# Decode states read unsplit in four bands of output rows, with a woven first group and diagonal blocks

## The diff under test

Five edits are made together.

1. *States unsplit.* `s_hi`, `s_lo`, ACT's `state_hi` and DVE's `state_lo` go. `q_seq` holds 32 query columns in plain float32. `seq_read` does eight float32 matmuls of 128 columns: quarter n of the state's columns goes to output partitions 32n to 32n+31. `last_chunk` writes two halves of 256 columns to partitions 0 to 47 and 64 to 111. ACT then copies the bank in six pieces in place of one, and reads `o2T` back in eight pieces in place of four.
2. *Diagonal blocks.* For the distances up to 8, only the four 32 x 32 blocks on a chunk's diagonal are computed (`block_levels`), each to its own 32 partitions; DVE's masks and sums shrink to match.
3. *Woven first group.* Six feature blocks are transposed first; the other ten and the gate product stand between the units of dense group 0. Rows are normalised in halves. DVE makes all `x_lo`. POOL builds the masks ahead of the row scales, and loads `wa2h` before them. `wa1` is loaded after the first two weight units.
4. *Matmuls of ones.* 48 before the first transposes and 6 before those of the rows; nothing reads what they write.
5. *Factor in the down sum.* DVE multiplies by ALPHA in the first addition; POOL's multiplication goes.

```diff
+WARM_FIRST, WARM_NEXT = 48, 6
+GATE_AFTER = {1: range(0, 4), 2: range(4, 6), 3: range(6, 8), 4: range(8, 10), 5: range(10, 12), 6: range(12, KT)}
...
-                pe.wait_ge(s_lo_ready, NSEQ * h + i + 1)
-                for d in range(DT):
-                    nc.tensor.matmul(gbank[3][0:QW, :], q_parts[:, d, i, :], s_hi[:, i % 2, d, :],
-                                     start=(i == 0 and d == 0), stop=False)
-                for d in range(DT):
-                    last = nc.tensor.matmul(gbank[3][0:48, :], q_parts[:, d, i, 0:48], s_lo[:, i % 2, d, :],
-                                            start=False, stop=False)
-                last.then_inc(s_read, 1)
+                s = i % S0_SLOTS
+                pe.wait_ge(s0_landed[s], 16 * (len(range(s, NSEQ, S0_SLOTS)) * h + i // S0_SLOTS + 1))
+                for d in range(DT):
+                    for n in range(NB):
+                        nc.tensor.matmul(gbank[3][DEC * n:DEC * (n + 1), 0:P], q_seq[:, d, i, :],
+                                         S0[:, s, d, n * P:(n + 1) * P], start=(i == 0 and d == 0),
+                                         stop=(i == NSEQ - 1 and d == DT - 1))
...
+            def block_levels(h, c, entries, use, out):
+
+                pe.wait_ge(g_free[c], g_available(h, c, use))
+                for m, buf in enumerate(entries):
+                    for d in range(DT):
+                        for r in range(0, CHUNK, BLOCK):
+                            cols = slice(c * CHUNK + r, c * CHUNK + r + BLOCK)
+                            ks = QK[:, DT + d, cols] if buf is None else lev[:, buf, d, cols]
+                            qs = QK[:, d, cols] if buf is None else ks
+                            last = nc.tensor.matmul(out(m, r), ks, qs, start=(d == 0), stop=(d == DT - 1))
+                return last
...
-                nc.tensor.matmul(gbank[3][0:48, :], att[0:48, 2, 0:48], vtok[0:48, 2, :], start=False, stop=False)
+                for q in range(2):
+                    nc.tensor.matmul(out(q), att[0:48, 2, 64:64 + O2_W], vtok[0:48, 2, q * half:(q + 1) * half],
+                                     start=True, stop=False)
                 for d in range(DT):
-                    w = QW if d == DT - 1 else 48
-                    last = nc.tensor.matmul(gbank[3][0:w, :], q_dec[:, d * 48:d * 48 + w], S[:, d, :],
-                                            start=False, stop=(d == DT - 1))
+                    for q in range(2):
+                        last = nc.tensor.matmul(out(q), q_dec[:, d, :], S[:, d, q * half:(q + 1) * half],
+                                                start=False, stop=(d == DT - 1))
...
+            def start_step(unit):
+
+                for k in (UK * unit + X_LEAD, UK * unit + X_LEAD + 1):
+                    if k < KT:
+                        x_transposed(k)
+                for k in GATE_AFTER.get(unit, ()):
+                    gate_rank(k)
...
-            for k in range(NB):
-                pool.wait_ge(x1_ready[0], k + 1)
-                pool.wait_ge(x1_ready[1], k + 1)
-                x = mix[:, NB * k:NB * (k + 1), :]
-                nc.gpsimd.tensor_scalar(x, x, ALPHA, None, ALU.mult).then_inc(acc_ready, 1)
```

More of the change, by code:

```diff
@@ L53 @@
 CHUNK = 128
+BLOCK = 32
 CONV0 = META - (CW - 1)
@@ L454, in _ @@
                     if first is not None:
-                        load_group(HG * h + j, w_in, 0, first + h * GW)
+                        load_group(HG * h + j, w_in, 0, first + h * GW, load_wa1 if h == 0 and j == 0 else None)
                         continue
@@ L489, in _, with keep_clock @@
         def _(pe):
+            def keep_clock(count):
+                for _ in range(count):
+                    nc.tensor.matmul(gbank[2][:, 0:P], ones[:, :], ones[:, :], start=True, stop=True)
+            pe.wait_ge(ones_ready, 1)
+            keep_clock(WARM_FIRST)
             pe.wait_ge(ident_ready, 1)
@@ L524, in _, with x_transposed @@
-            last.then_inc(g_full[3], 1)
+            keep_clock(WARM_NEXT)
+            def x_transposed(k):
+                n = k % X_BANKS
+                if X_FIRST[n] + k // X_BANKS > 0:
+                    pe.wait_ge(g_free[n], X_FIRST[n] + k // X_BANKS)
+                for i, rows in enumerate([P, P, T - 2 * P]):
+                    if k == 0:
+                        pe.wait_ge(rows_ready[i], 1)
+                    if k == KT // 2:
+                        pe.wait_ge(rows_ready[i], 2)
+                    last = transpose(gbank[n][:, i * P:i * P + rows], xrow[0:rows, i, k * P:(k + 1) * P], rows)
+                last.then_inc(g_full[n], 1)
@@ new lines, in gate_rank @@
+            def gate_rank(kt):
+                if kt == 0:
+                    pe.wait_ge(wa1_split, 2)
+                pe.wait_ge(x_lo_ready, kt + 1)
+                high = (gbank[3][0:RANK, 0:T], wa1_parts[:, kt, 0:RANK], x_lo[:, kt, :])
+                both = (gbank[3][0:WA_W, 0:T], wa1_parts[:, kt, :], x_hi[:, kt, :])
+                if kt == 0:
+                    nc.tensor.matmul(*both, start=True, stop=False)
+                    nc.tensor.matmul(*high, start=False, stop=False)
+                else:
+                    nc.tensor.matmul(*high, start=False, stop=False)
+                    last = nc.tensor.matmul(*both, start=False, stop=(kt == KT - 1))
+                    if kt == KT - 1:
+                        last.then_inc(g_full[3], 1)
@@ L526, in level @@
+            def start_step(unit):
[4 more added lines that the diff above has]
+                    gate_rank(k)
+            for k in range(X_LEAD):
+                x_transposed(k)
             def level(h, k, c, c0, w, entries, use):
@@ L968, in head @@
                                       tailrow[2:18]).then_inc(tail_stored, 16)
-                        rows_back(h, 3, "o2T", 48, 0, 2 * CHUNK - META)
+                        act.wait_ge(g_full[3], g_filled(h, 3, "o2T"))
+                        for n in range(NB):
+                            gain = params[:, P_GN + n:P_GN + n + 1]
+                            rows = gbank[3][:, n * O2_W:(n + 1) * O2_W]
+                            nc.scalar.activation(onT[:, n, SEQ:N], rows[:, 0:DEC], ACT.Copy, scale=gain)
+                            last = nc.scalar.activation(onT[:, n, SEQ - META:SEQ], rows[:, DEC:O2_W], ACT.Copy, scale=gain)
+                        last.then_inc(g_free[3], 1)
             def group_splits(g, first):
```

292 lines of the change are left out of this document (142 added, 150 removed).

## The computation

```python
h = layer_norm(h, ln_in_w, ln_in_b)
proj = u @ w_in                       # 2048 -> conv parts, q, k, v, g, a1 (rank 16), two gates
gk = log_sigmoid(a1 @ w_a2 + b_a2) / 16
# per head (4 heads, dk 256, dv 512), chunk by chunk:
a = einsum('nhtd,nhsd,nhtsd->nhts', q, k, decay)             # decay = exp(b_t - b_s), s <= t
o = a @ v + (q * exp(b)) @ s                                 # s is the recurrent state, 256 x 512
s = exp(b_last) * s + (k * exp(b_last - b)).T @ v
m = sigmoid(ga) * cb * short_conv(cc * cx) + sigmoid(gb) * rms(o) * silu(g)
h = layer_norm(ALPHA * h + m @ w_o, ln1_w, ln1_b)
f = square(relu(h @ w1)) @ w2
h = layer_norm(ALPHA * h + f, ln2_w, ln2_b)
```

## Baseline

| | |
|---|---|
| Median of 3 runs | 1961.93 us (1959.26 to 1962.19) |
| The profiled execution's own time | 1964.6 us |
| Its span, first to last instruction | 1962.8 us |
| PE busy | 98% of the span |
| DVE, ACT, POOL busy | 56%, 42%, 19% |
| Mean granted TensorE clock | 0.995 |
| HBM traffic | 167 GB/s over the span |

### Profiler output for the unedited kernel

How to read it: one execution, slowest core, us unless ns; L and a number is a source line. 1 busy time by engine, 2 the same in 40 slices (tenths; PEclk the granted TensorE clock), 3 DMA queues, 4 the chain that set the end, 5 groups by cost and what they waited for, 6 DMA issues and landing times.

```text
span 1962.8 us, 33540 instructions
## 1 busy us (share of the span) xinstructions
PE 1929.1 (98%) x14212; PEld 1863.3 (95%) x14212; DVE 1089.5 (56%) x1198; ACT 821.5 (42%) x1049; POOL 364.3 (19%) x423
## 2 busy tenths in 40 slices
PE   6999999999999999999999999999999999999997
PEld 4999889998899988999889999999999999999996
DVE  5556555565555655556565795444544454445555
ACT  5534445344453444534453363333433333333331
POOL 4250211402114121141200042000100010001400
PEclk9999999999999999999999999999999999999998
DMA  5645675456654566544655446555555555555552
GB/s 173 186 133 165 194 226 160 132 160 210 220 154 142 156 208 214 161 143 148 221 165 173 149 148 187 168 165 169 164 170 163 162 170 171 163 167 166 169 155 80
DMA packets 176204, 330.19 MB, mean 168 GB/s; under 512 B 11060, under 2 KB 29792, under 8 KB 175880
## 3 DMA queue, kind: packets, MB, share of 16 engines
q1 hardware_dynamic: 161016, 291.21, 49.0%
q10 hardware_dynamic: 9968, 19.16, 2.8%
q0 software_dynamic: 5072, 17.69, 2.8%
HBM read 306.59 MB, written 21.38 MB: 167 GB/s over the span
## 4 chain that ended last, share of the span: by engine, by line
PE 92%; DVE 3%; DMA 2%; ACT 1%; issue 1%; POOL 0%; ACTq 0%; SPq 0%; DVEq 0%; POOLq 0%
PE bank L379 28%; PE bank L377 28%; PE bank L378 28%; PE gbank L409 2%; DMA S<-in_state_gla 2%; DVE w_lo L357 1%; PE gbank L550 1%; PE gbank L534 1%; PE gbank L561 1%; PE gbank L564 1%; PE gbank L585 0%; DVE s_lo L1158 0%; DVE yrow L1569 0%; PE gbank L683 0%; DMA xrow<-in_x_prompt 0%
## 5 line engine op out<-in xcount | busy, mean ns | idle before, releaser
L357 DVE TENSOR_TENSOR w_lo<-raw,w_hi 128x1024 fp32r<-128x1024 f32 x544 | 717.6, 1323 | 788.2 <-ACT w_hi L352 788.1
L352 ACT ACTIVATE w_hi<-raw 128x1024 fp32r<-128x1024 f32 x544 | 574.5, 1058 | 907.3 <-PE bank L379 896.1
L377 PE MATMUL bank<-x_hi,w_hi 128*128 128x288 f32 (+2 forms) x3072 | 916.3, 298 | 2.2 <-DVE w_lo L357 2.2
L378 PE MATMUL bank<-x_lo,w_hi 128*128 128x288 f32 (+2 forms) x3072 | 910.7, 296 | 0.0
L379 PE MATMUL bank<-x_hi,w_lo 128*128 128x288 f32 (+2 forms) x3072 | 908.0, 296 | 0.0
L377 PEld LDWEIGHTS bank<-x_hi,w_hi 128*128 128x128 f32 x3072 | 578.0, 188 | 12.6 <-issue 6.6
L378 PEld LDWEIGHTS bank<-x_lo,w_hi 128*128 128x128 f32 x3072 | 578.1, 188 | 4.1 <-issue 2.9
L379 PEld LDWEIGHTS bank<-x_hi,w_lo 128*128 128x128 f32 x3072 | 577.2, 188 | 0.0
L379 PE MATMUL bank<-f_hi,w_lo 128*128 128x288 f32 x1280 | 379.4, 296 | 0.0
L377 PE MATMUL bank<-f_hi,w_hi 128*128 128x288 f32 x1280 | 378.9, 296 | 0.0
L378 PE MATMUL bank<-f_lo,w_hi 128*128 128x288 f32 x1280 | 373.3, 292 | 0.0
(11 more groups left out here) (248 smaller groups left out, 1064.7 us busy)
## 6 DMA issues: line engine op xcount, KB each, us to landing
raw<-in_w SPq DMA_DIRECT2D x256, 512.0 KB, 3.8
raw<-in_w_in SPq DMA_DIRECT2D x224, 512.0 KB, 3.7
out<-S ACTq DMA_DIRECT2D x36, 512.0 KB, 5.0
raw<-in_w_in SPq DMA_DIRECT2D x64, 256.0 KB, 3.0
S<-in_state_gla POOLq DMA_DIRECT2D x32, 512.0 KB, 6.7
raw<-in_w_o SPq DMA_DIRECT2D x32, 512.0 KB, 3.8
out<-yrow SPq DMA_DIRECT2D x8, 192.0 KB, 2.4
xrow<-in_x_prompt SPq DMA_DIRECT2D x2, 512.0 KB, 7.6
```

Source lines behind the costliest of these rows:

```text
L352: nc.scalar.activation(w_hi[:, s, :, :], raw[:, s, :, :], ACT.Copy).then_inc(hi_ready, 1)
L357: nc.vector.tensor_tensor(w_lo[:, s, :, :], raw[:, s, :, :], w_hi[:, s, :, :].bitcast(F32), ALU.subtract).then_inc(lo_ready, 1)
L377: nc.tensor.matmul(out, wh, a_hi[:, kt, c0:c1], start=(kt == 0), stop=False)
L378: nc.tensor.matmul(out, wh, a_lo[:, kt, c0:c1], start=False, stop=False)
```

## Timing with the edit

The kernel now needs 1.6% less time.

The changed kernel takes 1929.82 us (median of 4 runs, 1928.62 to 1930.13); the kernel before, run beside it, 1960.88 us. The ratio is 0.9841, its 95% interval 0.9824 to 0.9858: 31 us or 1.6% faster. The forecast was 1931, with 1918 to 1951 as the range. The profiled execution took 1929.91 us, its span is 1928.2 us at a mean granted clock of 0.995.

What follows compares the result with a forecast made beforehand. PE, busy 98% of the span, was taken as the bound. Terms -6.9 - 5.4 - 8.6 - 2.6 - 7.0 = -30.5 us gave 1934.1 for the profiled execution, 1931.4 for the median; forecast 1931, range 1918 to 1951.

Steps and rivals of the forecast that it cites:

- Four bands at once: PE's banded float32 matmuls: neighbours go to different bands, so four were taken to run together; a state read's rounds cost 0.50 us.
- two bands at once: Rival for PE's banded matmuls: only two bands overlap, reads +4.4 us, levels -6.5, sum -14.5, 1947 us; chance 0.17.
- streams that exclude each other: Rival for PE's banded matmuls: long float32 streams share one path, bands take turns, reads +33 us, 1988 us; chance 0.08.
- State read: PE's 32 decode-state reads: each falls from 0.95 to 0.73 us, 0.215 less, together -6.9 us.
- the stretch named as a sign: PE's state read: 0.7 to 0.8 us between the first banded record and `seq_write` would show the prediction right.
- The stagger: PE's state read: an estimated 0.014 us added to each of four rounds of 0.111 for staggered starts.
- The second estimate for the reads, -4.3 us: PE's state reads priced with the Trainium skill's 3.07x for four row tiles: 0.81 us a read, -4.3 us.
- Last chunk: PE's last chunk of each head: 2.96 us becomes 1.6 in two bands of 64, 1.35 a head, -5.4 us.
- Diagonal blocks: PE's small levels: -8.6 us after group 2 and -2.6 us after group 4.
- Woven start: Start to the end of group 0: unit 0 at 22.8 us instead of 38.88, end at 59.0, -7.0 us.
- Work taken off ACT, DVE or POOL alone is worth nothing: Whole kernel behind the start: PE is busy 98%, other engines at most 56%, so relieving only those gains nothing.
- Factor in the down sum at 0: Down sum: POOL's multiplications hide beside PE and DVE's new addition reads the same operands, so 0 us.

## Looking back

### Why the prediction was right, point by point

- **Four bands at once: right**, though the rows did not prove it. They showed "about two", and I put four down to the order of the list. One band alone gives +41.5 us, and the order is worth at most 0.6 us. What the starts fit is a list for each band, not the neighbourhood of records. With this two rivals fall: two bands at once, and streams that exclude each other.
- **State read: right, and its size too.** From the dense product ahead of a read to the one behind its write it is 1.58 us on average before (without the waits for `S`) and 1.37 after: 0.21 less, as predicted (0.215). The rounds take 0.48 us (0.50 predicted) and the changes of form some 0.25 (0.23), but these are spread: 0.09 before the first record, 0.09 ahead of the write and the rest in the write. That is why the stretch named as a sign, first banded record to `seq_write`, is 0.57 and not 0.7 to 0.8. The stagger is not added in each round: the rounds follow each other in 0.109 us whatever the stagger. The rest of the difference (-8.0 instead of -6.9) is the waits for `S`, 1.1 us before, which went with the rests on DVE.
- **The second estimate for the reads, -4.3 us**, does not add up as written: (0.95 - 0.81) x 32 is 4.5. The reads gained more, 6.8 without the waits.
- **Last chunk: right, 5.0 us for 5.4.** Counted with the dense product that it holds up, it takes 3.28 us before and 2.03 after (272.48 to 275.76 and 260.19 to 262.22).
- **Diagonal blocks: right**, 12.2 us for 11.2 between dense products; undone alone, they cost 10.9 in the time, because the issue gap of 1.6 us goes with them.
- **Woven start: right in its steps, 1.1 us too good.** The scale came at 14.58 us (14.5), unit 0 at 22.77 (22.8), the slow stretch where I let it stand. A block of transposes costs 0.53 us and not 0.46, since the 48 row one changes the form twice. In executions that stay at full clock group 0 ends near 58.6, slightly better than the forecast.
- **"Work taken off ACT, DVE or POOL alone is worth nothing": wrong**, in three places: -2.4 us at the transposes, -1.1 at the waits ahead of the state writes, -2.7 at the MLP. I took shares of busy time (42% and 56%) for slack. But ACT and DVE run fixed lists, and where a round of 1.05 us stands just ahead of what PE needs next, it is late there, at any share.
- **Factor in the down sum at 0: wrong.** "POOL's multiplications hide beside PE" looked at PE and not at DVE beside them, whose `w_lo` took 3.9 us instead of 1.23. No run tests this alone; but no other wait stands there, and every kernel without the multiplications has only the one wait of 0.7 us.
- **The sum.** Between the two profiled executions the gain is 34.7 us and not 30.5, mainly by the 6.2 us that were put at nothing, less the issue gap; between the medians it is 31.1. The executions of the kernel before spread over 3 us and the profiled one, 1964.6, took longer than each of them, so the terms of the table are right for these two executions, and their sum is some 3 us too large for the median. That the forecast lies within 1.2 us of the median is in part luck.

### What to carry to other kernels

A matmul that needs few output rows can be cut by columns into four bands of 32 rows: in float32 the four run together, in any order, for one change of form before and one behind. Price the changes of form (0.09 to 0.14 us each) as you price the work, and put like forms together. Many short records in a row have a price of their own: look for a gap behind them that belongs to no wait, and at the packets of code beside it. Before an edit on a mostly idle engine is priced at nothing, look up what each of its instructions stands directly ahead of, and what runs beside it on the neighbouring engine.

### What was not expected of the hardware

- The bands start as if each took records from the list on its own: four records of one band in a row do not hold up the next band (0.594 us a read against 0.574).
- DVE's `w_lo` of 1.23 us takes 3.9 us while POOL multiplies 128 x 1152 elements beside it.
- The record of the granted clock begins only at the first rise (26.75 us without the ones); ahead of it the column reads 1.00 while a product takes 0.24 us. The later fall to 0.50 comes in some executions of the same start and not in others, so one profile of a start does not tell what an edit did to the clock.
- A gap of 0.85 to 1.97 us that stands at one place in PE's list and not at one piece of work, 2.26 to 2.43 us behind the start of a packet of code that came after 266 products (in the changed kernel) instead of some 127; most likely PE waits for its code there.
